# The second norm's scale and shift: from every reader's transposed copy to one write of the rows

### Which function is being tuned?

```python
mix = jnp.einsum('blk,kd->bld', jnp.concatenate([y_pool, y_lru], axis=-1), p['w_out'])
x = x + gate1 * mix
hn2 = _rmsnorm(x, p['g_norm_ffn']) * (1 + scale2) + shift2
x = x + gate2 * _ec_moe(hn2, p['w_router'], p['w_exp_gate'], p['w_exp_up'], p['w_exp_down'])
...
def _ec_moe(h, w_router, w_exp_gate, w_exp_up, w_exp_down):
    flat = h.reshape(N, D)
    aff = jax.nn.softmax(jnp.einsum('nd,de->ne', flat, w_router).astype(jnp.float32), axis=-1)
    cap = EC_FACTOR * N // N_EXPERTS
    g, idx = lax.top_k(aff.T, cap)
    xs = flat[idx]
    hid = jax.nn.silu(jnp.einsum('ecd,edf->ecf', xs, w_exp_gate)) * jnp.einsum('ecd,edf->ecf', xs, w_exp_up)
    out = jnp.einsum('ecf,efd->ecd', hid, w_exp_down) * g[..., None].astype(h.dtype)
...
```

### What does the change do?

The rows that go to DRAM are now the finished input of the experts. VectorE multiplies the normed rows by a row of scales and adds a row of shifts, both broadcast to all partitions, and every later reader (router and experts) only copies its transposed tile out of PSUM. The scale and shift vectors are turned into rows and loaded as the gates are, so 64 lines go through DRAM where 32 did. The router's transposes move on TensorE from between the two halves of the next tile's product to behind six of the eight chunks of its second half. On VectorE the second of the two single rounds in a tile's turn is taken out; the last tile's turn ends with four rounds in place of three. For the experts, ScalarE's and VectorE's 16 operations become three.

```diff
         h_t = sb("h_t", [P, KC, T], stack=phase1)
         h_flat = h_t[:, :, :].rearrange("p k t -> p (k t)")
-        g1 = h_flat[:, 0:2 * D].rearrange("p (s d) -> p s d", s=2)
+        bc = h_flat[:, 0:6 * D].rearrange("p (v s d) -> p v s d", v=3, s=2)
         g2 = h_flat[:, 7 * D:9 * D].rearrange("p (s d) -> p s d", s=2)
         x_in_stack = ExitStack()
...
             sp.dma_start(mod_lines, mod_turned).then_inc(lines_stored, 16)
             sp.wait_ge(lines_stored, 16)
-            sp.dma_start(g1[:, :, :].rearrange("p s d -> p (s d)"), mod_line[0:2 * D].partition_broadcast(P))\
+            sp.dma_start(bc[:, 0, :, :].rearrange("p s d -> p (s d)"), mod_line[0:2 * D].partition_broadcast(P))\
               .then_inc(gate1_loaded, 16)
-            sp.dma_start(g2[:, :, :].rearrange("p s d -> p (s d)"), mod_line[2 * D:4 * D].partition_broadcast(P))\
+            sp.dma_start(bc[:, 1:3, :, :].rearrange("p v s d -> p (v s d)"), mod_line[2 * D:6 * D].partition_broadcast(P))\
+              .then_inc(norm2_loaded, 16)
+            sp.dma_start(g2[:, :, :].rearrange("p s d -> p (s d)"), mod_line[6 * D:8 * D].partition_broadcast(P))\
               .then_inc(gate2_loaded, 16)
             for s in range(2, NT):
                 load_residual(s)
             sp.wait_ge(mix_done, NT)
             for j in range(UPE):
                 if j == 10:
-                    sp.wait_ge(xn2_ready, NT)
+                    sp.wait_ge(hn2_ready, NT)
                 load_expert(0, j)
             with sp.Fori(1, NE) as e:
...
                 if s < NT:
                     act.wait_ge(rstd2_ready, s + 1)
-                    act.activation(xn2[:, s % 2, :], x1[:, s % 2, :], ACT.Copy, scale=rstd[:, 1, s:s + 1])\
+                    act.activation(hn2[:, s % 2, :], x1[:, s % 2, :], ACT.Copy, scale=rstd[:, 1, s:s + 1])\
                        .then_inc(xn2_ready, 1)
                     if s + 2 < NT:
                         mixer_high(s + 2)
                     act.wait_ge(hn2_turned, s + 1)
                     if s >= 2:
                         act.wait_ge(logits_done, s - 1)
-                    st = stream(TILES[s])
-                    for k in range(KC):
-                        last_i = act.activation(hn2_t[:, s % 2, k, :], ps[:, 4 + k // 4, (k % 4) * P:(k % 4 + 1) * P],
-                                                ACT.Identity, scale=scale_a[:, k, st:st + 1],
-                                                bias=mod[:, SHIFT2 + k, st:st + 1])
+                    for h in range(2):
+                        last_i = act.activation(hn2_t[:, s % 2, 4 * h:4 * h + 4, :],
+                                                ps[:, 4 + h, :].rearrange("p (k n) -> p k n", k=4), ACT.Copy)
                     last_i.then_inc(hn2_t_ready, 1)
 
...
 
                 act.wait_ge(x_turned, e + 1)
-                for k in range(4):
-                    act.activation(xt[:, k, 0:CAP_L], ps[:, 6, k * P:(k + 1) * P], ACT.Identity,
-                                   scale=scale_a[:, k, 0:1], bias=mod[:, SHIFT2 + k, 0:1])
-                for k in range(4):
-                    last_i = act.activation(xt[:, k, CAP_L:CAP], ps[:, 5, k * CAP_C:(k + 1) * CAP_C], ACT.Identity,
-                                            scale=scale_a[:, k, 1:2], bias=mod[:, SHIFT2 + k, 1:2])
-                last_i.then_inc(xt_front, 1)
+                act.activation(xt[:, :, CAP_L:CAP], ps[:, 5, 0:KC * CAP_C].rearrange("p (k n) -> p k n", k=KC), ACT.Copy)
+                act.activation(xt[:, 0:4, 0:CAP_L], ps[:, 6, :].rearrange("p (k n) -> p k n", k=4), ACT.Copy)\
+                   .then_inc(xt_front, 1)
 
             def expert(e, is_last):
...
                 pool.dma_start(y_rows[t * P:(t + 1) * P, :], x1[:, s % 2, :]).then_inc(y_stored[s % 2], 16)
                 root(1, s, sq2_ready, rstd2_ready)
-                pool.wait_ge(xn2_ready, s + 1)
-                pool.dma_start(h_rows[t * P:(t + 1) * P, :], xn2[:, s % 2, :]).then_inc(h_stored[s % 2], 16)
+                pool.wait_ge(hn2_ready, s + 1)
+                pool.dma_start(h_rows[t * P:(t + 1) * P, :], hn2[:, s % 2, :]).then_inc(h_stored[s % 2], 16)
             pool.wait_ge(h_stored[0], 16 * ((NT + 1) // 2))
             pool.wait_ge(h_stored[1], 16 * (NT // 2))
...
             link(one_plus_scale(SCALE2, "g_ffn"))
             dve.wait_ge(pooled, NG)
-            for v, src in enumerate((mod[:, GATE1:GATE1 + KC, :], mod[:, GATE2:GATE2 + KC, :])):
+            for v, src in enumerate((mod[:, GATE1:GATE1 + KC, :], scale_a[:, :, :], mod[:, SHIFT2:SHIFT2 + KC, :],
+                                     mod[:, GATE2:GATE2 + KC, :])):
                 dve.tensor_copy(mod_cols[:, 16 * v:16 * v + 16].rearrange("p (s k) -> p s k", s=2),
                                 src.rearrange("p k s -> p s k")).then_inc(lines_ready, 1)
             out_weight_low(1)
             dve.wait_ge(lines_turned, 1)
-            dve.tensor_copy(mod_turned, ps[0:4 * KC, 7, 0:P]).then_inc(lines_kept, 1)
+            dve.tensor_copy(mod_turned, ps[0:8 * KC, 7, 0:P]).then_inc(lines_kept, 1)
             mixer_low(0)
             out_weight_low(2)
...
                     b = 2 * (s % 2)
                     dve.tensor_tensor(x1[:, s % 2, :], ps[:, b:b + 2, :].rearrange("p b n -> p (b n)"),
-                                      g1[:, stream(t), :], ALU.mult).then_inc(mix_read, 1)
+                                      bc[:, 0, stream(t), :], ALU.mult).then_inc(mix_read, 1)
                     dve.wait_ge(mix_read, s + 1)
                     dve.tensor_tensor(x1[:, s % 2, :], x1[:, s % 2, :], x_res[:, s % 2, :], ALU.add).then_inc(x1_ready, 1)
...
                 if s >= 1:
                     softmax_rows(s - 1)
+                if s < NT:
+                    dve.wait_ge(xn2_ready, s + 1)
+                    if s == 0:
+                        dve.wait_ge(norm2_loaded, 16)
+                    link(dve.tensor_tensor(hn2[:, s % 2, :], hn2[:, s % 2, :], bc[:, 1, stream(t), :], ALU.mult))
+                    dve.tensor_tensor(hn2[:, s % 2, :], hn2[:, s % 2, :], bc[:, 2, stream(t), :], ALU.add)\
+                       .then_inc(hn2_ready, 1)
                 if s + 2 < NT:
                     mixer_low(s + 2)
-                if TILES_A < s < NT:
-                    rounds(1)
                 if s >= 1:
                     affinities(s - 1)
                 if s >= TILES_A:
-                    rounds(3 if s == NT - 1 else 2)
+                    rounds(4 if s == NT - 1 else 2)
             rounds(2 * ROUNDS)
             for n in range(CAP_C // 8):
...
 
                 dve.wait_ge(x_turned, e + 1)
-                for k in range(4, KC):
-                    dve.tensor_scalar(xt[:, k, 0:CAP_L], ps[:, 7, (k - 4) * P:(k - 3) * P], scale_a[:, k, 0:1],
-                                      mod[:, SHIFT2 + k, 0:1], ALU.mult, ALU.add)
-                for k in range(4, KC):
-                    ins = dve.tensor_scalar(xt[:, k, CAP_L:CAP], ps[:, 4, k * CAP_C:(k + 1) * CAP_C], scale_a[:, k, 1:2],
-                                            mod[:, SHIFT2 + k, 1:2], ALU.mult, ALU.add)
-                ins.then_inc(xt_back, 1)
+                dve.tensor_copy(xt[:, 4:8, 0:CAP_L], ps[:, 7, :].rearrange("p (k n) -> p k n", k=4)).then_inc(xt_back, 1)
 
             def scatter_index(e):
...
                         pe.wait_ge(w_out_lo, 2)
                     out_product(s, 0, range(KC))
+                    if s == 0:
+                        pe.wait_ge(w_out_lo, D // UW)
+                    out_product(s, 1, range(KC - 2))
                 if 0 <= s - 2 < NT:
                     t = s - 2
...
                 if 0 <= s - 1 < NT:
                     t = s - 1
-                    pe.wait_ge(xn2_ready, t + 1)
+                    pe.wait_ge(hn2_ready, t + 1)
                     if t >= 1:
                         pe.wait_ge(hn2_t_ready, t)
                     for k in range(KC):
-                        ins = pe.transpose(ps[:, 4 + k // 4, (k % 4) * P:(k % 4 + 1) * P], xn2[:, t % 2, k * P:(k + 1) * P],
+                        ins = pe.transpose(ps[:, 4 + k // 4, (k % 4) * P:(k % 4 + 1) * P], hn2[:, t % 2, k * P:(k + 1) * P],
                                            ident[:, :])
                     ins.then_inc(hn2_turned, 1)
                 if s < NT:
-                    if s == 0:
-                        pe.wait_ge(w_out_lo, D // UW)
-                    out_product(s, 1, range(KC))
+                    out_product(s, 1, range(KC - 2, KC))
                 if 0 <= s - 1 < NT:
                     t = s - 1
...
                     pe.transpose(ps[:, 6 + k // 4, (k % 4) * P:(k % 4 + 1) * P], x_l[:, k * P:(k + 1) * P], ident[:, :])
                 for k in range(KC):
-                    ins = pe.transpose(ps[:, 5 - k // 4, k * CAP_C:(k + 1) * CAP_C], x_c[:, k * P:(k + 1) * P],
+                    ins = pe.transpose(ps[:, 5, k * CAP_C:(k + 1) * CAP_C], x_c[:, k * P:(k + 1) * P],
```

(18 more changed lines are left out.)

### What does the profiler show before the change?

One profiled execution on the slowest core, in us unless ns is written; L12 is line 12 of the kernel. 1 busy time (PEld: TensorE's weight loads), 2 busy tenths in 40 slices (PEclk: granted clock), 3 DMA queues, 4 the chain that ended last, 5 costly groups with the idle time before them and its releaser, 6 DMA issues.

```text
span 1345.2 us, 20473 instructions
## 1 busy us (share of the span) xinstructions
PE 1216.5 (90%) x8373; PEld 1075.5 (80%) x8373; DVE 425.2 (32%) x881; ACT 314.9 (23%) x685; POOL 201.7 (15%) x229
## 2 busy tenths in 40 slices
PE   2799798999899815999999999999999999999992
PEld 0565455555688715999999999999999999999992
DVE  3233897765436893101101101111110110110123
ACT  4406345433354401101101101101111110110122
POOL 2033462010011101011011011011011011011022
PEclk9999899999899956999999999999999999999996
DMA  9823211223342392798998998998898998898854
GB/s 326 259 67 125 94 42 53 94 86 105 139 142 94 130 354 88 258 282 246 297 293 243 299 290 244 299 288 248 288 299 248 289 293 254 280 285 266 283 166 169
DMA packets 251716, 289.32 MB, mean 215 GB/s; under 512 B 5952, under 2 KB 239600, under 8 KB 251424
## 3 DMA queue, kind: packets, MB, share of 16 engines
q1 hardware_dynamic: 239560, 253.84, 58.4%
q0 software_dynamic: 10592, 30.19, 8.8%
q10 hardware_dynamic: 1528, 4.81, 0.9%
HBM read 265.20 MB, written 23.61 MB: 215 GB/s over the span
## 4 chain that ended last, share of the span: by engine, by line
PE 59%; ACT 1%; POOL 0%; DVE 0%; DMA 0%; issue 0%; POOLq 0%; ACTq 0%; DVEq 0%
PE ps L1445 56%; PE ps L1405 1%; PE ps L1416 1%; PE ps L1407 1%; DMA x_c<-h_rows,gi_ctx 0%; ACT junk L633 0%; POOL rstd L670 0%; POOL out_dram L797 0%; PE ps L1422 0%; ACT xt L611 0%; DVE o_c L1163 0%; DVE o_l L1171 0%; DVE x_l L1212 0%; ACT junk L646 0%; POOL rstd L671 0%
## 5 line engine op out<-in xcount | busy, mean ns | idle before, releaser
L1445 PE MATMUL ps<-xt,raw 128*128 128x144 f32 x3072 | 383.5, 287 | 2.7 <-ACT xt L614 2.7
L1445 PEld LDWEIGHTS ps<-xt,raw 128*128 128x128 f32 x3072 | 380.2, 191 | 2.7 <-issue 2.7
L1445 PE MATMUL ps<-hid,more 128*128 128x144 f32 x2048 | 255.1, 287 | 0.0
L1445 PEld LDWEIGHTS ps<-hid,more 128*128 128x128 f32 x2048 | 251.7, 190 | 0.4
L1306 PE MATMUL ps<-h_t,raw 128*128 128x384 f32 x576 | 192.4, 495 | 18.9 <-ACT r_a L526 17.7
L1306 PEld LDWEIGHTS ps<-h_t,raw 128*128 128x128 f32 x576 | 110.2, 193 | 99.6 <-ACT r_a L526 22.6
L1131 DVE TENSOR_TENSOR hid<-ps,gate_s 128x288 f32<-128x288 f32 x64 | 29.3, 457 | 398.9 <-PE ps L1445 398.9
L1445 PE MATMUL ps<-xt,more 128*128 128x144 f32 x1024 | 128.1, 286 | 0.0
L1445 PEld LDWEIGHTS ps<-xt,more 128*128 128x128 f32 x1024 | 126.5, 190 | 0.0
L597 ACT ACTIVATE gate_s<-ps 128x288 f32<-128x288 f32 x64 | 26.3, 410 | 426.9 <-PE ps L1445 426.9
L753 POOL TENSOR_TENSOR spare<-spare 128x1 f32<-128x1 f32 x34 | 6.5, 190 | 705.6 <-DVE o_l L1171 567.6
(11 more groups left out here) (259 smaller groups left out, 1110.6 us busy)
## 6 DMA issues: line engine op xcount, KB each, us to landing
more<-in_w_exp_down_dram SPq DMA_DIRECT2D x64, 1024.0 KB, 5.0
raw<-in_w_exp_gate_dram SPq DMA_DIRECT2D x48, 1024.0 KB, 7.5
raw<-in_w_exp_up_dram SPq DMA_DIRECT2D x48, 1024.0 KB, 8.5
raw<-in_w_mod_dram SPq DMA_DIRECT2D x24, 1024.0 KB, 11.0
more<-in_w_exp_gate_dram SPq DMA_DIRECT2D x16, 1024.0 KB, 5.8
more<-in_w_exp_up_dram SPq DMA_DIRECT2D x16, 1024.0 KB, 5.0
raw<-in_w_in_dram SPq DMA_DIRECT2D x6, 1024.0 KB, 6.6
y_rows<-x POOLq DMA_DIRECT2D x9, 512.0 KB, 5.0
```

The lines of the kernel that those rows point to most:

```text
L1445: ins = pe.matmul(ps[:, j % BANKS, i * CAP:(i + 1) * CAP], e_unit(j)[:, c, i * P:(i + 1) * P], src[:, c, :], start=(c == 0), stop=(c == KC ...
```

### How fast was the old version?

| what | us |
|---|---|
| median of 3 runs (lowest, highest) | 1347.03 (1346.78, 1347.7) |
| the profiled execution's own time | 1347.03 |
| its span | 1345.2 |
| TensorE waits for the last result of the top-k on VectorE (one wait) | 30.4 |
| VectorE waits for the mix of a tile (7 waits, longest 7.9) | 31.7 |
| VectorE waits for the high part of the mixer's rows, from ScalarE (7 waits) | 16.3 |
| VectorE busy in 440 to 460 of the span | 17.69 |
| VectorE busy in 480 to 516 | 31.51 |
| TensorE busy in 700 to 1320 (the experts) | 619.46 |

### What was predicted before the run?

VectorE was taken to bound the end of top-k, with gapless experts behind it: +10.4 us there, 1.5 back at the first expert's input, 0.3 and 0.3 for small copies and router, sum +9.5: 1356.5 us, range 1351.5 to 1360.5.

### What happened to the run time?

Run time went up by 0.74%.

The changed kernel takes 1357.38 us (median; 1357.14 to 1358.57) where the kernel before took 1347.37 us in the same comparison: a ratio of 1.0074, 95% interval 1.0056 to 1.0091. Its profiled execution has a span of 1354.8 us against 1345.2. 1356.5 us had been forecast.

The account below looks back on a forecast made before the run.

Parts of the forecast that it names:

- one wait: TensorE at the end of top-k: its 30.4 us wait for the last result shows that VectorE sets the end.
- The last tile's turn: VectorE's start on the last tile: near 466.6, 2.3 us later, after a late affinity copy and two rounds of 2.16 us.
- Three rounds more: VectorE at the last tile's start: 11 rounds done where it had been 14, so 6.5 us more to do.
- The last turn: VectorE's last tile: new pair costs 2.4 us, wait for normed rows about 0.5; the 1.27 us logits wait goes.
- 10.4 was forecast: End of top-k on VectorE: later start, rounds left over and longer last turn together add 10.4 us.
- The two more small copies and the router's product: Copies ahead of the first tile cost 0.3 us; router's product, six matmuls behind its transposes, may cost another 0.3.
- The first expert's input: Start of the first expert: two copies need about 1.0 us instead of 1.50 plus about 1.0, so 1.5 come back.
- the forecast of +9.5: Whole kernel: the sum of all terms, +9.5 us, giving 1356.5 us.
- The strongest way to the other side: VectorE's idle time absorbs pairs and moved rounds; only cheaper first input counts: 1345.5 us. Chances: faster 0.05, within 0.2% 0.04.

### Why was the prediction right?

**The main cause.** The kernel became 10.0 us slower because VectorE ended the top-k selection 10.55 us later (its last operation began at 521.00 us of the span, not 510.45), and the gather, the first expert and all that follow hang on its indices: the gather began 5.2 us after that operation in both kernels. Three parts of the change do this together: the multiply and add of every tile (the pair), three top-k rounds moved from between the tiles to behind them, and a transpose on TensorE that VectorE's affinity copy waits for. With all three undone or cut to one column and the rest of the change kept, the kernel took 1346.24 us, 0.9985 (0.9975 to 0.9994) of the kernel before (1348.37 us in that comparison).

**What bounds the stage.** The prediction read this from one wait, TensorE's 30.4 us for the last top-k result, and from the gapless experts behind it. After the change the same wait is 36.9 us. VectorE was busy for 35.70 of the 40 us from 425 to 465, and its turn for the last tile began without any wait for the mix. Of the other 4.3 us, 3.3 were waits for something else: three of 0.73 us for ScalarE's normed rows and one of 1.09 for the transpose of the probabilities. Its new operations take 1.23 us each for 128x1024. The Trainium skill, VectorE: DVE Perf Modes, section "The TRN2 errata", gives (N+151)/0.96 ns for an fp32 tensor_tensor add, from which 1224 ns is an estimate for N = 1024. The trace agrees.

**The sum, term by term.** The last tile's turn was to begin 2.3 us later, because in the eighth tile's turn the affinity copy would wait for a transpose that ends near 462, with two rounds behind it; it began 2.1 later (466.38 against 464.28), and by that way: the copy waited 1.09 us, until 461.76. Three rounds more were to be left at that point, 6.5 us; they were, since only 11 rounds were done where there had been 14, at 2.155 us a round. The last turn was to grow by 2.4 for the pair and 0.5 for a wait, less the 1.27 us wait for the last logits that ended; the wait was 0.74, and the turn up to the maximum of the last logits grew from 14.48 to 16.47 us, 2.0. Together 2.1 + 6.5 + 2.0 = 10.6 where 10.4 was forecast. The two more small copies and the router's product ahead of the last tile were given 0.3 each: the mixing stage began 0.13 us later, and a tile on TensorE takes 14.00 us in place of 13.95. Both lie already in the 2.1 us, which is counted from the start of the span, so nothing is left for this term of 0.6. The first expert's input was to give back 1.5 us; from ScalarE's first copy to the first product it took 0.86 us instead of 2.63, 1.8 less, but TensorE's first 256 matmuls then took 34.29 instead of 33.58 us, so 1.1 was left. In the profiled executions this closes: 10.64 for the first transposes of the first expert, less 1.77, plus 0.71, is 9.58, and the spans differ by 9.6. That the forecast of +9.5 comes so near is in part luck: the term of 0.6 that was not there and the 0.7 of the first matmuls that had not been foreseen cancel.

**The step that carried the forecast** was that in-order streams were followed through, not only busy time. Nine pairs of 2.45 us are 22 us of new work, and VectorE waited 31.7 us for mixes before, so a comparison of totals would have called the change free. Which of that waiting lies at the late tiles decides. The experiments show how far the parts depend on one another. With the transpose back in its old place and the rest of the change kept, four kernels tell them apart. Neither the full pair nor the moved rounds: 1346.24 us. The moved rounds alone (pair on one column): 1352.79, 6.5 more. The full pair alone: 1353.96, 7.7 more. Both: 1354.49, 8.2 more, not 14.2. So either of the two alone brings most of the loss, and the second adds 0.5 or 1.7 us. At the end of the top-k the same steps are 6.4, 6.7 and 8.2 us; that the full pair alone shows 7.7 in the time fits TensorE's first 256 matmuls, which took 1.24 us more in its profiled execution. The late transpose comes on top with 2.1 us at the end of the top-k, and 2.9 to 3.9 in the time of the kernel, depending on whether the medians or the differences to each one's own kernel before are compared. Cutting the pair to one column with the late transpose in place won only 1.6 us at the end of the top-k, since the affinity copy then waited 3.22 us in place of 1.09 for the same transpose. No single price per part exists: a part costs what exceeds the waiting that is left where it stands, and nothing where another wait covers it. For the same reason moving the rounds out of the turns was nearly neutral here: with the pair in, a turn without the third round takes VectorE just the 14.00 us of TensorE's tile, and with it 16.1.

**The strongest way to the other side** was that the pairs and moved rounds fill waiting time throughout, so that only the cheaper input of the first expert counts, 1.5 us less than before. Such a gain, 2.1 us, came only with pair, transpose and rounds all taken back. The waiting was at the wrong place: of the 31.7 us that VectorE waited for mixes before, only 8.2 lay behind 404 us of the span, 5.8 of them ahead of the fifth tile; from there on the rounds already used the time.

What stays open: moving the work of the pair to another engine was not tried, and no run has the late transpose together with the rounds in their old places, so what the transpose costs there is not shown.

### What carries over to other kernels?

When work is added to an engine whose last result everything waits for, write down its program order from the first turn in which it no longer waits for its producer, and place each wait by the producer's own timeline; total idle time says little, as it may all lie before that point. A transpose of 0.27 us that was moved on an engine off the path cost 2.1 us on the one that copies its result. Filler work (here top-k rounds) belongs where the engine would wait: there it was worth 6.5 us. Once a turn is full, moving it in or out changes little, here 0.5 us.

### What did the runs show of the hardware?

Fewer, larger copies from PSUM were cheap: one 128x512 copy on ScalarE took 0.59 us and one on VectorE 0.69, where four 128x128 operations with scale and bias took 1.50 us on ScalarE. How much of this the scale and bias make is not shown apart, but a plain copy of 128x128 on ScalarE took 0.28 us, so four times the elements took only 2.1 times as long. The Trainium skill, Perfetto Trace Analysis, section "Optimizing Scalar/DVE Operations", says that each such operation carries an overhead per instruction and that larger ones can raise throughput if the engine is saturated. The trace agrees on the overhead by the two copies above; here ScalarE was idle, and it counted because TensorE waited for it.

Not expected was that a faster start is partly given back. TensorE has waited 36.9 us for the top-k when the first expert begins, its granted clock is 0.50 there, and these rows of the changed kernel show where it rises (stretch, its length, PE busy, PEld, DVE, ACT, POOL, granted clock, DMA share, GB/s):

```profile
537.00:539.00 2.00, 2.00 (x11) 2.00 (x10) 0.00 (x0) 0.00 (x0) 0.00 (x0) 0.50 0.54 217
539.00:541.00 2.00, 2.00 (x17) 2.00 (x17) 0.00 (x0) 0.41 (x1) 0.00 (x0) 0.98 0.00 0
```

In the kernel before it rose here:

```profile
527.00:529.00 2.00, 2.00 (x11) 2.00 (x11) 0.00 (x0) 0.00 (x0) 0.28 (x1) 0.56 0.84 270
529.00:531.00 2.00, 2.00 (x19) 2.00 (x18) 0.00 (x0) 0.12 (x1) 0.00 (x0) 1.00 0.02 6
```

The first product began at 533.58 after and at 524.71 before, so the lower level of 1.2 GHz lasted about 5.5 us into it after and about 4.1 us before: 1.4 us more at half the rate, which accounts for the 0.71 us. Over the six profiled executions with the new input the first 256 matmuls took 33.16 to 34.40 us, and the 33.58 us of the kernel before lie between. The clock rose 3.2 us into the product in the shortest and 5.7 us into it in the longest, and half of this difference is again the difference of their times. So nothing marks the 0.71 us as a price of the change; but each kernel was profiled once, so a spread between executions of one kernel is not shown by itself. A forecast across such a start cannot be finer than about 1.2 us.
